# Decoder step with routed experts: first gather and last scatter by a selection matrix on the matrix engine

## The chip, the cores and the metric

One core of a Trainium2 chip runs the whole step as one program. Five engines work side by side and meet through semaphores: PE (TensorE, matrix products into the eight banks of PSUM), DVE (VectorE), ACT (ScalarE), POOL (GpSimd) and SP, which here only issues transfers. The metric is the device time of one execution in microseconds; of several runs the median counts.

## The reference, cut to what matters

Two groups of tokens, 256 of a prompt and 64 of running samples, go through two layers and a last RMS norm. The second half of the second layer is the part that changes: a router picks two of eight experts for every token, each expert is a SwiGLU of 1408 hidden columns, and the weighted sum is added to the residual.

```
logits = (h @ w_r).astype(jnp.float32) + b_r.astype(jnp.float32)
top_v, top_i = lax.top_k(logits, TOP_K)
wts = jax.nn.softmax(top_v, axis=-1)
...
for e in range(N_EXPERTS):
    out = out + gate[..., e:e + 1] * _swiglu(h, e_gate[e], e_up[e], e_down[e])
...
x = x + g2 * ffn
y = _rmsnorm(x, p['final_g'])
```

Everything is computed in float32. Products with weights are made in three passes of a faster format (high part by high part, high by low, low by high); small products are plain float32.

## The kernel before, in words

Activations lie transposed: 8 tiles of 128 model columns by 320 tokens (`xT` the residual, `hT` the normalised tokens). The program is in stages, in a fixed order on each engine. The ones that matter here are the last four.

**Router.** The residual is finished tile by tile, normalised by DVE and ACT, and PE makes the logits from `hT` (L2304) once the router's weights are loaded; POOL issues those loads (`router_loads`) after the whole residual is done, `x_ready` 4. PE turns the logits and the tokens into token rows; DVE ranks the tokens of each expert, and makes `Psel`, three blocks of 128 tokens by 128 slots with a one where a token has a slot (L2668). Up to 128 tokens of an expert are taken in one round; there is one round with these inputs.

**First gather.** Token rows are copied out of PSUM by ACT (L2338) and stored to DRAM by POOL (`token_rows_store`). PE works out the row number of each slot from `Psel` (L2524), DVE turns it into integers, and POOL gathers 128 rows by an indirect transfer (L2352). PE turns them (L2530), ACT and DVE split them into high and low parts (L2610, L2681), and the first weights matmul can start (L2562).

**Experts.** A loop over eight experts, on every engine one body (`each_expert`). An expert has 12 chunks of weights of 1408 KB: eight for gate and up, four for the output. SP loads chunks into a ring of four; ACT copies the high part (L334), DVE makes the low part (L2496), into three buffers that PE uses in turn; SP may load a chunk when DVE has split the one four before it. POOL gathers the next expert's rows in mid-expert, and when an expert's output `ye` (128 slots by 1024) is ready it adds those rows to `expert_sums` in DRAM by an indirect transfer (L2372). ACT may overwrite `ye` when that has landed. The last expert, too, loads and splits the first chunks of a following one, which nobody uses.

**Last sums and norm.** When the last rows are added, SP loads the sums as token rows (L2821), PE turns them (L2602), DVE applies the gate and adds them to the residual in two halves, ACT squares, PE sums the squares over columns (`last_square_sums`, L766), ACT takes the root (L627), and the output is scaled and stored.

POOL runs one list in order. Between the storing of `cv` and the router it splits out-projection weights (L324).

Of the kernel before, what the change touches and what calls it, by code (L numbers as in the profile page):

```python
# [21 lines left out]
F32 = mybir.dt.float32  # L22
F32R = mybir.dt.float32r
I32 = mybir.dt.int32
ALU = mybir.AluOpType
# [4 lines left out]
P = 128  # L30
D = 1024
# [158 lines left out]
def program(nc, ctx, a, o):  # L190
# [361 lines left out]
    class Norm:  # L552


        def __init__(self, n, layer, sc, sh, at_sq, at_hs, hi=None, lo=None, bank=5):
# [7 lines left out]
            else:  # L563
# [6 lines left out]
             4: Norm(4, None, 0, 0, n_arena - KT * T, None, bank=0)}  # L570
    first_square, y_tile = sem("first_squares"), sem("output_tile")
    first_total, last_total = sem("first_square_totals"), sem("last_square_total")
# [167 lines left out]
    def first_square_sums(pe):  # L740
# [6 lines left out]
        mm.then_inc(sums_ready, 1)  # L747

    def last_square_totals(dve):
        nm = norms[4]  # L750
        for m in range(5, KT):
            dve.wait_ge(sq_tile, KT * nm.i + m + 1)
            dve.drain()
            add = nc.vector.tensor_tensor(nm.sq[:, 4, :], nm.sq[:, 4, :], nm.sq[:, m, :], ALU.add)
        add.then_inc(last_total, 1)

    def last_square_sums(pe):
        nm = norms[4]
        pe.wait_ge(x_tile, KT * nm.i + 4)
        for m in range(5):  # L760
            if m < 4:
                pe.wait_ge(sq_tile, KT * nm.i + m + 1)
            else:
                pe.wait_ge(last_total, 1)
            for b, c in enumerate(TOKEN_BLOCKS):
                mm = nc.tensor.matmul(ps[:, nm.bank + b, 0:1], nm.sq[:, m, c:c + P], ones[:, 0:1],  # L766
                                      start=m == 0, stop=m == 4)
        mm.then_inc(sums_ready, 1)
# [1489 lines left out]
    rows_in = aE.take(D)  # L2258
    h2_store = nc.dram_tensor("token_rows", [T, D], F32).ap()
    y_store = nc.dram_tensor("expert_sums", [T + CAP, D], F32).ap()  # L2260
    aQ = Area(at_hidden)
    rw = aQ.take(KT, NE)
    rbB = aQ.take(NE)
# [17 lines left out]
    EX0, EX_DVE, EX_ACT = 2, 3, 1  # L2281
    ex_pe = Steps(sem("expert_pe"), ["rows", "rows_turned"], EX0)
# [3 lines left out]
    y_landed = [sem(f"expert_sums_landed{b}") for b in range(3)]  # L2286
    Y0_DONE = 64
# [5 lines left out]
    def router_loads(pool):  # L2293
        pool.wait_ge(x_ready, 4)
# [63 lines left out]
    def expert_pool(pool):  # L2358
        token_rows_store(pool)
        pool.wait_ge(ex_dve.sem, 2)  # L2360
        next_put_rows()
        expert_rows(pool)

        def body(e, t):
            pool.wait_ge(ex_dve.sem, ex_dve.at("rows", t))
            expert_rows(pool)
            pool.wait_ge(y_summed, 16 * t + Y0_DONE)
            pool.wait_ge(ye_done, 4 * t + 8)
# [4 lines left out]
                                         compute_op=ALU.add).then_inc(y_summed, 16)  # L2373
# [166 lines left out]
    def expert_tensor(pe):  # L2540
# [57 lines left out]
        for n in range(3):  # L2598
            rows = P if n < 2 else TS
            pe.wait_ge(y_landed[n], 16)  # L2600
            for q in range(KT):
                mm = nc.tensor.transpose(ps[:, q, n * P:n * P + rows], h2_rows[0:rows, n, q * P:q * P + P],  # L2602
                                         ident[0:rows, 0:rows])
                if n == 2 and q % 4 == 3:
                    mm.then_inc(last_pe, 1)
# [492 lines left out]
```

## Time and profile before

| | |
|---|---|
| median of 3 runs | 1466.07 us (1461.1 to 1471.56) |
| the profiled execution's own time | 1465.97 us |
| its span | 1464.3 us |
| mean granted PE clock | 0.935 of full speed |
| PE busy | 1293.6 us, 88% of the span |
| DVE, ACT, POOL busy | 889.1, 630.2, 213.2 us |
| DMA | 337.42 MB, mean 230 GB/s |

The span is the profiled stretch from the first to the last instruction. Busy time says how long an engine had an instruction under way, not how well it was used. The last stage of the span, from 1400 on, has PE busy for 36.73 of 64.30 us, the hundred before for 99.20 of 100.

### The profile page before, as it was taken

The page shows a single profiled execution, that of the slowest core. Times are in us where ns is not written, and L with a number is a line of the kernel's source. Part 1 is how long each engine was busy: PE and PEld are TensorE (multiplying, and loading weights), DVE is VectorE, ACT ScalarE, POOL GpSimd, SP SyncE. Part 2 cuts the span into 40 slices and gives each one's busy share as a digit, 9 for nine tenths or more (in the row PEclk, how much of TensorE's full clock was granted, in tenths as well). Part 3 has the DMA queues.
Part 4 walks back from the last instruction along what each step waited for, and adds up shares of the span by engine and source line. Part 5 has one row for each costly group of instructions (what it writes and reads, how often), then busy time and mean ns, then how long its engine had stood idle before and what let it go on. Part 6 is the DMA issues. An engine that isn't in the chain of part 4 may idle for free.

```text
span 1464.3 us, 29124 instructions
## 1 busy us (share of the span) xinstructions
PE 1293.6 (88%) x11885; PEld 1160.4 (79%) x11885; DVE 889.1 (61%) x1189; ACT 630.2 (43%) x689; POOL 213.2 (15%) x165
## 2 busy tenths in 40 slices
PE   4899799757787889999988989985999999999993
PEld 2788554346675679999988989983999999999992
DVE  2565733474335455553655585574788888888882
ACT  1454222322231133333222053334777777777761
POOL 1000134100000100001642030341120011111010
PEclk9999989889887989999998999996999999999995
DMA  8566699534223344444434333354899999999994
GB/s 332 207 227 225 235 387 392 199 126 195 118 118 148 115 168 164 158 145 163 154 116 182 131 115 105 140 211 157 303 365 352 384 370 345 360 374 361 358 373 139
DMA packets 52974, 337.42 MB, mean 230 GB/s; under 512 B 6528, under 2 KB 6672, under 8 KB 23632
## 3 DMA queue, kind: packets, MB, share of 16 engines
q1 hardware_dynamic: 42416, 296.52, 53.3%
q0 software_dynamic: 10464, 39.53, 7.9%
q8 instruction: 73, 1.20, 0.3%
q14 instruction: 21, 0.17, 0.0%
HBM read 324.30 MB, written 11.73 MB: 229 GB/s over the span
## 4 chain that ended last, share of the span: by engine, by line
PE 46%; issue 34%; DVE 7%; DMA 4%; POOLq 3%; ACT 2%; POOL 2%; DVEq 1%; SPq 1%; ACTq 0%
PE ps L345 28%; PE ps L357 2%; PE ps L507 2%; DMA ring<-in_w_mod 2%; POOLq L2351 1%; PE ps L1687 1%; PE ps L1679 1%; POOLq L2370 1%; PE ps L1104 1%; POOL arena L2352 1%; PE ps L1779 1%; DMA expert_sums<-arena,row_table 1%; DMA arena<-in_cache_k 1%; DMA arena<-in_cache_v 1%; PE ps L2084 1%
## 5 line engine op out<-in xcount | busy, mean ns | idle before, releaser
L2496 DVE TENSOR_TENSOR wexp<-ring,wexp 128x2816 fp32r<-128x2816 f32 x98 | 300.8, 3089 | 49.3 <-ACT wexp L334 49.2
L334 ACT ACTIVATE wexp<-ring 128x2816 fp32r<-128x2816 f32 x98 | 249.5, 2554 | 24.8 <-DMA ring<-in_exp_w 15.5
L345 PE MATMUL ps<-hx_hi,wsplit 128*128 128x320 f32 x1088 | 250.9, 315 | 5.1 <-DVE hx_lo L691 2.6
L345 PEld LDWEIGHTS ps<-hx_hi,wsplit 128*128 128x128 f32 x1088 | 185.3, 190 | 13.9 <-issue 9.6
L2562 PE MATMUL ps<-wexp,xg_hi 128*128 128x352 f32 x512 | 169.1, 330 | 3.6 <-DVE xg_lo L2681 2.7
L334 ACT ACTIVATE wsplit<-ring 128x2048 fp32r<-128x2048 f32 (+1 forms) x60 | 119.7, 1994 | 117.1 <-PE ps L345 77.5
L345 PE MATMUL ps<-hx_lo,wsplit 128*128 128x320 f32 x544 | 169.2, 311 | 0.0
L2564 PE MATMUL ps<-wexp,xg_lo 128*128 128x352 f32 x512 | 165.3, 323 | 0.0
L2563 PE MATMUL ps<-wexp,xg_hi 128*128 128x352 f32 x512 | 165.2, 323 | 0.0
L324 POOL TENSOR_TENSOR wsplit<-ring,wsplit 128x2048 fp32r<-128x2048 f32 (+1 forms) x16 | 86.2, 5389 | 347.1 <-ACT wsplit L334 347.1
L345 PE MATMUL ps<-wexp,he_hi 128*128 128x256 f32 x704 | 128.6, 285 | 0.0
L345 PEld LDWEIGHTS ps<-wexp,he_hi 128*128 128x128 f32 x704 | 109.7, 192 | 0.0
L345 PEld LDWEIGHTS ps<-hx_lo,wsplit 128*128 128x128 f32 x544 | 103.3, 190 | 0.0
L2562 PEld LDWEIGHTS ps<-wexp,xg_hi 128*128 128x128 f32 x512 | 96.9, 189 | 8.0 <-issue 8.0
L345 PE MATMUL ps<-wexp,he_lo 128*128 128x256 f32 x352 | 99.8, 284 | 0.0
L2563 PEld LDWEIGHTS ps<-wexp,xg_hi 128*128 128x128 f32 x512 | 97.3, 190 | 0.0
L2564 PEld LDWEIGHTS ps<-wexp,xg_lo 128*128 128x128 f32 x512 | 96.8, 189 | 0.0
L345 PE MATMUL ps<-hid_hi,wsplit 128*128 128x320 f32 x352 | 77.7, 310 | 2.2 <-issue 2.2
L345 PE MATMUL ps<-wsplit,gx_hi 128*128 128x256 f32 (+1 forms) x384 | 70.4, 286 | 7.3 <-DVE gx_lo L691 5.9
L586 DVE TENSOR_TENSOR arena<-arena 128x320 f32<-128x320 f32 x18 | 63.6, 3533 | 21.6 <-ACT arena L613 21.6
L357 PE MATMUL ps<-ring,cT 128*32 128x256 f32 x768 | 55.5, 438 | 23.3 <-DMA ring<-in_w_mod 17.2
L345 PEld LDWEIGHTS ps<-wexp,he_lo 128*128 128x128 f32 x352 | 67.6, 192 | 0.0
(411 smaller groups left out, 2304.2 us busy)
## 6 DMA issues: line engine op xcount, KB each, us to landing
ring<-in_exp_w SPq DMA_DIRECT2D x102, 1408.0 KB, 8.5
ring<-in_w_mod SPq DMA_DIRECT2D x48, 1024.0 KB, 7.8
ring<-in_ffn_gu SPq DMA_DIRECT2D x22, 1024.0 KB, 4.8
arena<-in_cache_k SPq DMA_DIRECT2D x64, 256.0 KB, 6.1
arena<-in_cache_v POOLq DMA_DIRECT2D x64, 256.0 KB, 5.7
ring<-in_w_in_o SPq DMA_DIRECT2D x16, 1024.0 KB, 4.9
ring<-in_w_in_e SPq DMA_DIRECT2D x13, 1024.0 KB, 5.0
ring<-in_ffn_down SPq DMA_DIRECT2D x8, 1408.0 KB, 5.9
```

What stands on the lines that cost most here:

```text
L324: eng.tensor_tensor(lo, slot_view(g0, k, kt, n), hi.bitcast(F32), ALU.subtract).then_inc(lo_ready, 1)
L334: return nc.scalar.activation(out, in_, ACT.Copy)
L345: mm = nc.tensor.matmul(out, u, v, start=first and p == 0, stop=last and p == 2)
L357: mm = nc.tensor.matmul(ps[32 * c:32 * c + 32, bank, 0:2 * P], cT[:, 2 * k + q, :], w[:, q, 256 * c:256 * c + 256], start=k + q == 0, stop ...
L507: mm = nc.tensor.matmul(ps[:, pbank(G_OUT_E, c) + t, 0:T], w[:, q, t * P:t * P + P], mixT[:, q, :], start=q == 0, stop=q == KT - 1)
L586: nc.vector.tensor_tensor(nm.total, nm.total, nm.sq[:, m - 1, :], ALU.add).then_inc(total_tile, 1)
L1104: nc.tensor.matmul(ps[32 * j:32 * j + 32, 2 * par + hf, :], Qs[par][:, j, :], Kp[par][:, 4 * hf:4 * hf + 4, j, :], start=True, stop=True)
L1679: last = mm_(ps[r, 4 + h, at + x * RC:at + x * RC + w], PM[r, g, lhs, :], PM[r, g, r0:r1, :].rearrange("p a s -> p (a s)"), start=True, st ...
L2496: eng.tensor_tensor(lo, ring[:, expert_slot(j), :], hi.bitcast(F32), ALU.subtract).then_inc(lo_exp, 1)
L2562: nc.tensor.matmul(out, xg_hi[:, q, :], hi[:, q, :], start=q == 0, stop=False)
L2563: nc.tensor.matmul(out, xg_hi[:, q, :], lo[:, q, :], start=False, stop=False)
L2564: mm = nc.tensor.matmul(out, xg_lo[:, q, :], hi[:, q, :], start=False, stop=q == KT - 1)
```

## The change

Six things are changed.

1. The first expert's rows are not gathered. PE multiplies the token rows, still on chip, with `Psel`: for each of 8 column tiles, three float32 matmuls (one per block of tokens) give the 128 slots transposed, in two halves, each with its own semaphore step; ACT and DVE split a half at a time. Row numbers come behind that, in bank 5.
2. Each pass of POOL's loop adds the rows of the expert before (the first adds zeros to spare rows), and then gathers for the next one.
3. After its loop POOL loads the sums of the first seven experts as token rows, while PE is still in the last expert, and writes which slot belongs to which token. PE turns the sums, tile by tile, and on top of each tile in PSUM it adds the last expert's `ye` times a matrix `token_is` of slots by tokens, which DVE makes after its loop. DVE finishes the residual tile by tile and adds up the squares as it goes, and the norm's sums are made as in the other norms.
4. The router's loads, and the zeroing of `expert_sums` (from a tile of zeros, in one transfer of 1792 pieces), are issued before POOL splits the out-projection's weights.
5. ACT loads the table of the exponential before it works on the norm's tiles, and splits chunk 1 of the first expert behind the router's work; DVE likewise.
6. SP no longer loads the sums.

```
@@ router_loads
-        pool.wait_ge(x_ready, 4)
+        pool.wait_ge(h_ready, 3)
+        nc.gpsimd.memset(zeros, 0.0)
+        pool.drain()
+        pool.dma_start(y_store.rearrange("a b -> (a b)").rearrange("(p x c) -> p x c", p=P, c=2 * P),
+                       zeros.unsqueeze(1).to_broadcast([P, (T + CAP) * D // (2 * P * P), 2 * P])
+                       ).then_inc(y_summed, 16)
@@ expert_pool
-        pool.wait_ge(ex_dve.sem, 2)
-        next_put_rows()
-        expert_rows(pool)
+        pool.wait_ge(first_rows, 1)
+        nc.gpsimd.tensor_tensor(put_next, spare_id, zero_id, ALU.add)
+        pool.drain()
         def body(e, t):
-            pool.wait_ge(ex_dve.sem, ex_dve.at("rows", t))
-            expert_rows(pool)
             pool.wait_ge(y_summed, 16 * t + Y0_DONE)
-            pool.wait_ge(ye_done, 4 * t + 8)
+            pool.wait_ge(ye_done, 4 * t + 4)
...
+            pool.wait_ge(ex_dve.sem, ex_dve.at("rows", t))
+            expert_rows(pool)
         each_expert(pool, body)
+        n = pool.value_load(rounds_i[0:1, 0:1], min_val=1, max_val=3)
+        pool.wait_ge(y_summed, n * (16 * NE) + Y0_DONE)
+        nc.gpsimd.tensor_tensor(put_at, put_next, zero_id, ALU.add)
+        for b in range(3):
+            rows = P if b < 2 else TS
+            pool.dma_start(h2_rows[0:rows, b, :], y_store[b * P:b * P + rows, :]).then_inc(y_landed, 16)
...
+        nc.gpsimd.tensor_tensor(slot_ids[:, 4:7], slot_ids[:, 1:4], slot_ids[:, 0:1].to_broadcast([P, 3]),
+                                ALU.add).then_inc(slots_numbered, 1)
@@ experts_zero
-        for r in range(0, T + CAP, P):
-            n = min(P, T + CAP - r)
-            pool.dma_start(y_store[r:r + n, :], ye[0:n, :]).then_inc(y_summed, 16)
+    def first_tokens():
+        for half in range(2):
+            for q in range(4 * half, 4 * half + 4):
+                for n in range(3):
+                    rows = P if n < 2 else TS
+                    mm = nc.tensor.matmul(ps[:, 6 + half, (q % 4) * CAP:(q % 4) * CAP + CAP],
+                                          h2_rows[0:rows, n, q * P:q * P + P],
+                                          Psel[0:rows, n, :].bitcast(F32), start=n == 0, stop=n == 2)
+            mm.then_inc(ex_pe.sem, 1)
@@ expert_tensor
-        expert_row_ids(0)
-        pe.wait_ge(ex_dve.sem, 2)
-        pe.wait_ge(rows_landed, 16)
-        turn_rows()
+        first_tokens()
+        expert_row_ids(0, FIRST_BANK)
...
+        pe.wait_ge(y_landed, 48)
+        for q in range(KT + 4):
+            if q == 2:
+                pe.wait_ge(ex_dve.sem, n_all * (3 * NE) + EX_DVE)
+            if 4 <= q < KT:
+                pe.wait_ge(ye_done, n_all * (4 * NE) + (q - 3))
+            if q < KT:
+                for n in range(3):
+                    rows = P if n < 2 else TS
+                    nc.tensor.matmul(ps[:, last_bank(q), n * P:n * P + rows], h2_rows[0:rows, n, q * P:q * P + P],
+                                     ident[0:rows, 0:rows], start=n == 0, stop=False, is_transpose=True)
+            x = q - 4
+            if x == 0:
+                pe.wait_ge(slots_known, 1)
+            if x >= 0:
+                nc.tensor.matmul(ps[:, last_bank(x), 0:T], ye[:, x * P:x * P + P], token_is, start=False,
+                                 stop=True).then_inc(last_pe, 1)
@@ expert_scalar
-        act.wait_ge(rt_dve.sem, rt_dve.at("rounds"))
-        act.wait_ge(ex_pe.sem, 2)
-        tokens_hi_scalar()
+        for half in range(2):
+            act.wait_ge(ex_pe.sem, half + 1)
+            nc.scalar.activation(xg_hi[:, 4 * half:4 * half + 4, :].rearrange("p k c -> p (k c)"),
+                                 ps[:, 6 + half, :], ACT.Copy).then_inc(ex_act.sem, 1)
+        act.wait_ge(first_rows, 1)
@@ expert_vector, after the loop
-        dve.drain().then_inc(last_ye, 1)
-        for half in range(2):
...
+        dve.wait_ge(slots_numbered, 1)
+        for b in range(3):
+            rows = P if b < 2 else TS
+            last = nc.vector.tensor_scalar(token_is[:, b * P:b * P + rows], cst["iota"][:, 0:rows],
+                                           slot_ids[:, 4 + b:5 + b], ones[:, 0:1], ALU.is_equal, ALU.mult)
+        last.then_inc(slots_known, 1)
+        nm = norms[4]
+        for m in range(KT):
+            dve.wait_ge(last_pe, m + 1)
...
+            nc.vector.tensor_tensor(gtmp[:, :].rearrange(bs, s=DS), sums[:, TP:T].rearrange(bs, s=DS),
+                                    modT[:, 1, G2 + m, 1:NC_].unsqueeze(2).to_broadcast([P, NB, DS]), ALU.mult)
+            nc.vector.scalar_tensor_tensor(x[:, 0:TP], sums[:, 0:TP], modT[:, 1, G2 + m, 0:1], x[:, 0:TP],
+                                           ALU.mult, ALU.add)
             dve.drain()
...
+            nc.vector.tensor_tensor(x[:, TP:T], x[:, TP:T], gtmp[:, :], ALU.add).then_inc(x_tile, 1)
+            if m >= 2:
+                dve.wait_ge(sq_tile, KT * nm.i + m)
+                nc.vector.tensor_tensor(nm.total, nm.total, nm.sq[:, m - 1, :], ALU.add).then_inc(total_tile, 1)
+            dve.drain()
@@ the blocks of POOL, ACT and PE
         pool.dma_start(o["cv"], vtk[0:TS, 2, :]).then_inc(kv_stored, 16)
+        router_loads(pool)
         pool.wait_ge(lo_ready, S_OUT_O + 2)
...
-        router_loads(pool)
         experts_zero(pool)
...
+        nc.scalar.activation(small[:, 46:47], eps, ACT.Exp)
         high_scalar(act, norms[3])
+        router_scalar(act)
         expert_hi(act, 1, 0)
-        nc.scalar.activation(small[:, 46:47], eps, ACT.Exp)
-        router_scalar(act)
         expert_scalar(act)
...
-        last_square_sums(pe)
+        square_sums(pe, norms[4])
```

PE between the router and the first expert, before (`arena` holds token rows and router data, `tokens_to_slots` is `Psel`; the numbers behind the names are rows by columns):

```order
L2524 MATMUL ps<-arena,tokens_to_slots 128x3 [waits token_rows_copied,expert_dve]
L2524 MATMUL ps<-arena,tokens_to_slots 128x3 x2
L2530 MATMUL ps<-consts,arena 128x128 [waits expert_rows_landed,expert_dve]
L2530 MATMUL ps<-consts,arena 128x128 x7
L2449 TENSOR_LOAD rounds_i [waits router_dve]
```

The same place in the changed program:

```order
L2538 MATMUL ps<-tokens_to_slots,arena 128x128 [waits token_rows_copied,expert_dve]
L2538 MATMUL ps<-tokens_to_slots,arena 128x128 x23
L2523 MATMUL ps<-arena,tokens_to_slots 128x3 x3
L2451 TENSOR_LOAD rounds_i [waits router_dve]
L2451 ISA x2
```

The wait for landed rows is gone from PE; 24 float32 matmuls of 128 columns stand where 8 turns stood, and the row numbers come after them.

POOL from the storing of `cv` to the store of the token rows, in the changed program (`row_table` holds integer row numbers):

```order
L2897 DMA out_cv<-arena 64x2048 [waits v_ready_sample]
L2281 MEMSET arena 128x256 [waits h_ready]
L2283 DMA expert_sums<-arena 1792x1x256
L2286 DMA arena<-in_router_w 128x64
L2287 DMA arena<-in_router_b 128x8
L324 TENSOR_TENSOR wsplit<-ring,wsplit 128x2048 [waits weights_hi,weights_lo]
L324 TENSOR_TENSOR wsplit<-ring,wsplit 128x2048 [waits weights_hi] x5
L2516 MEMSET arena 128x1024 [waits x_ready,shift_rows_stored,outputs_stored]
L2517 MEMSET row_table 128x1
L2337 DMA token_rows<-arena 128x1024 [waits token_rows_copied] x2
```

Rows L2281 to L2287 stood, as two loads and four stores, behind the six L324; they are now in front of them.

DVE after its last expert, in the changed program:

```order
L2764 TENSOR_SCALAR arena<-arena 128x27
L2455 REGISTER_ALU
L2455 COMPARE_AND_BRANCH
L2770 TENSOR_SCALAR arena<-consts,arena,ones 128x128 [waits slots_numbered]
L2770 TENSOR_SCALAR arena<-consts,arena,ones 128x128
L2770 TENSOR_SCALAR arena<-consts,arena,ones 128x64
L2779 TENSOR_TENSOR gtmp<-ps,modT 128x64 [waits expert_sums_turned]
L2781 SCALAR_TENSOR_TENSOR xT<-ps,modT,xT 128x256
L2784 TENSOR_TENSOR xT<-xT,gtmp 128x64
```

The three rows L2770 are new and PE waits for them; the three after them come once per tile, where one wait per four tiles stood.

## Rows read from the trace of the kernel before

**Rows 1.** The page's first line:

```profile
span 1464.3 us, 29124 instructions
```

**Rows 2.** Windows: length, busy PE, PEld, DVE, ACT, POOL, then PEclk, DMA share, GB/s:

```profile
1300.00:1400.00 100.00, 99.20 (x695) 97.46 (x694) 84.17 (x55) 76.49 (x57) 14.61 (x10) 1.00 0.96 365
...
1405.00:1410.00 5.00, 4.71 (x36) 4.46 (x36) 2.66 (x5) 3.42 (x4) 0.00 (x0) 1.00 1.01 421
```

**Rows 3.** The chain that ended last, behind the last expert: start, length, engine, line:

```profile
1425.47 1.62 POOLq L2370
1428.00 10.79 DMA expert_sums<-arena,row_table
1438.81 3.47 DMA arena<-expert_sums
...
1449.42 5.65 PE ps L766 x30
```

**Rows 4.** Timeline of the router, PE, ACT, DVE: start, length, operation, [idle before, releaser]:

```profile
990.26 5.85 PE L2304 MATMUL ps<-hT,arena 128*8 128x320 f32 x16 [3.74 <-DMA arena<-in_router_b]
996.62 0.32 PE L2310 MATMUL ps<-consts,arena 8*128 8x8 f32 x3 [0.52 <-ACT arena L2332]
...
987.90 1.70 ACT L649 ACTIVATE hT<-hT,modT 128x256 f32<-128x256 f32 x4 [3.93 <-DVE hT L680]
...
994.47 3.09 DVE L2496 TENSOR_TENSOR wexp<-ring,wexp 128x2816 fp32r<-128x2816 f32 x1 [1.99 <-ACT wexp L334]
```

**Rows 5.** Timeline from the selection matrix to the first weights matmul, DVE, PE, ACT:

```profile
1003.04 0.86 DVE L2668 TENSOR_SCALAR tokens_to_slots<-consts,arena 128x128 fp32r<-128x128 f32 x3
...
1014.89 1.94 PE L2530 MATMUL ps<-consts,arena 128*128 128x128 f32 x8 [9.41 <-DMA arena<-token_rows,row_table]
...
1017.99 1.22 DVE L2681 TENSOR_TENSOR xg_lo<-ps,xg_hi 128x1024 fp32r<-128x1024 f32 x1 [11.95 <-ACT xg_hi L2610]
...
1018.22 1.28 ACT L334 ACT_TABLE_LOAD   x1 [0.26 <-issue]
1019.51 2.55 ACT L334 ACTIVATE wexp<-ring 128x2816 fp32r<-128x2816 f32 x1
...
1019.58 0.63 PE L2562 MATMUL ps<-wexp,xg_hi 128*128 128x352 f32 x1 [2.75 <-DVE xg_lo L2681]
```

**Rows 6.** Windows around the first expert's start and after the last matmul (PEclk third from last):

```profile
1020.00:1025.00 5.00, 5.00 (x22) 5.00 (x22) 2.90 (x1) 3.35 (x2) 0.00 (x0) 0.62 0.00 0
...
1429.00:1430.00 1.00, 0.00 (x0) 0.00 (x0) 0.00 (x0) 0.00 (x0) 0.59 (x1) 0.99 0.78 214
```

**Rows 7.** PE's float32 matmuls: one burst of the timeline, then groups by shape (busy, mean ns):

```profile
871.30 1.22 PE L2084 MATMUL ps<-hT,arena 128*128 128x128 f32 x4
...
L2084 PE MATMUL ps<-hT,arena 128*128 128x128 f32 x64 | 11.7, 308 | 3.9 <-POOL arena L2206 3.9
...
L507 PE MATMUL ps<-hT,ring 128*128 128x320 f32 x128 | 37.0, 454 | 0.0
```

**Rows 8.** Timeline of DVE at one residual tile of the out-projection:

```profile
975.35 0.49 DVE L586 TENSOR_TENSOR arena<-arena 128x320 f32<-128x320 f32 x1 [0.22 <-ACT arena L613]
...
980.96 0.48 DVE L597 SCALAR_TENSOR_TENSOR xT<-ps,modT,xT 128x256 f32<-128x256 f32 x1 [2.12 <-PE ps L345]
981.36 0.21 DVE L599 TENSOR_TENSOR gtmp<-ps,modT 128x64 f32<-128x64 f32 x1
981.67 0.22 DVE L604 TENSOR_TENSOR xT<-xT,gtmp 128x64 f32<-128x64 f32 x1
```

**Rows 9.** Timeline after the last expert, DVE and ACT:

```profile
1427.16 0.18 DVE L2735 TENSOR_SCALAR arena<-arena 128x27 f32<-128x27 f32 x1
...
1455.09 0.26 ACT L627 ACTIVATE small<-ps,small 128x3 f32<-128x3 f32 x1 [1.53 <-PE ps L766]
```

**Rows 10.** Timeline of POOL around the moved loads:

```profile
933.52 4.66 POOL L324 TENSOR_TENSOR wsplit<-ring,wsplit 128x2048 fp32r<-128x2048 f32 x1 [55.26 <-ACT wsplit L334]
...
990.89 2.12 POOL L2519 DMA_DIRECT2D expert_sums<-arena  x4 [5.95 <-issue]
```

More of the change, by code:

```diff
@@ L2258, in program @@
     rows_in = aE.take(D)
+    token_is = aE.take(T)
+    slot_ids = aE.take(7)
+    assert aE.at <= n_arena - KT * T
+    aR0 = Area(at_lnv + EC // P * T)
+    rw = aR0.take(KT, NE)
+    rbB = aR0.take(NE)
+    zeros = aR0.take(2 * P)
     h2_store = nc.dram_tensor("token_rows", [T, D], F32).ap()
@@ L2285, in program @@
     y_summed, put_taken = sem("expert_sums_added"), sem("expert_rows_taken")
-    y_landed = [sem(f"expert_sums_landed{b}") for b in range(3)]
-    Y0_DONE = 64
+    first_rows = sem("first_expert_rows")
+    y_landed, slots_known = sem("expert_sums_landed"), sem("slots_by_token")
+    slots_numbered = sem("slots_numbered")
+    Y0_DONE = 16
     silu_e, hid_e = sem("expert_silu"), sem("expert_hidden")
@@ L2593, in body, with last_bank @@
                     pe.wait_ge(ex_dve.sem, ex_dve.at("rows", t))
-                    pe.wait_ge(rows_landed, 16 * t + 32)
+                    pe.wait_ge(rows_landed, 16 * t + 16)
                     turn_rows()
         each_expert(pe, body)
-        pe.wait_ge(last_ye, 2)
[L2598 to L2605, printed above, removed]
-    last_ye, last_pe = sem("last_ye"), sem("expert_sums_turned")
+        n_all = pe.value_load(rounds_i[0:1, 0:1], min_val=1, max_val=3)
+        pe.wait_ge(y_landed, 48)
[15 more added lines that the diff above has]
+                                 stop=True).then_inc(last_pe, 1)
+    last_pe = sem("expert_sums_turned")
+    def last_bank(q):
+        return (q + 4) % 8
     def tokens_hi_scalar():
@@ L2702, in expert_vector @@
         dve.drain().then_inc(hid_e, 2)
-        tokens_lo_vector(dve, EX_ACT)
+        for half in range(2):
+            dve.wait_ge(ex_act.sem, half + 1)
+            flat = xg_hi[:, 4 * half:4 * half + 4, :].rearrange("p k c -> p (k c)")
+            nc.vector.tensor_tensor(xg_lo[:, 4 * half:4 * half + 4, :].rearrange("p k c -> p (k c)"),
+                                    ps[:, 6 + half, :], flat.bitcast(F32), ALU.subtract
+                                    ).then_inc(ex_dve.sem, 1)
+        dve.wait_ge(ex_pe.sem, EX_PE)
+        rows_vector(dve, FIRST_BANK, first_rows)
         def body(e, t):
@@ L2817, in load_weights @@
             sp.wait_ge(landed[expert_slot(j)], 16 * expert_use(j, n * NE))
-        sp.wait_ge(y_summed, n * (16 * NE) + Y0_DONE)
-        for b in range(3):
-            rows = P if b < 2 else TS
-            sp.dma_start(h2_rows[0:rows, b, :], y_store[b * P:b * P + rows, :]).then_inc(y_landed[b], 16)
     CONST_LOADS = [
```

74 lines of the change are left out of this document (22 added, 52 removed).

## The prediction, made before the changed kernel had run

> **What bounds the kernel now.** I read the windows first, then the chain that ended last, then the timelines at the two places that the chain names, and last the groups by shape for prices. The profiled execution took 1465.97 us for a span of 1464.3 [rows 1], so 1.7 us lie around the span; the median of the runs, 1466.07, is the same to 0.1, and I sum against the profiled one. A difference under 1%, 14.7 us, counts as no change here.
>
> In the expert loop PE is busy for 99.2 of 100 us while DVE has 84 and ACT 76 [rows 2]. Each expert's time is PE's, and no edit here takes a matmul out of the loop. The transfers are close behind, at 0.96 of their engines. What can be won lies in front of the loop and behind it, where PE waits. In front: the first router matmul waits 3.74 us for a load of the router [rows 4], and the turning of the first expert's rows waits 9.41 us for the gather [rows 5]. Behind: POOL is released by the last output at 1425.47, the adding transfer takes 10.79 us, the load of the sums 3.47, and the root of the last norm comes at 1455.09 [rows 3, 9]. That is 29.6 us with hardly any arithmetic in it.
>
> **Router loads.** They go out some 50 us earlier, so the logits start when the first tile is ready: ACT's four tiles take 1.70 from 987.90, the first is there at 988.3 [rows 4]. That is 1.9 us before 990.26. The second four tiles keep their time, so I take 1.4 of it. DVE had a weights split of 3.09 from 994.47 to 997.56 in front of the logits, which PE had begun to turn at 996.62, a turn of 0.32 [rows 4]; with that split behind the router DVE starts about 0.5 earlier. ACT's table of the exponential is loaded while it waits those 3.93 us for DVE, at no cost; without that cover it would cost the 1.28 of a table load [rows 4, 5]. Sum: **1.9 us won** (0.5 to 2.5).
>
> On POOL the loads and the zeroing now stand ahead of six splits. POOL sat idle for 55.26 us before the first of them [rows 10]; four transfers of at most 128 rows cost it 2.12 us to issue, so 4 ns a row, and 1792 pieces at that price are 7.5 us. The idle time covers this seven times over.
>
> **First expert.** From the finished selection matrix (1003.04 + 0.86 = 1003.90) to the first weights matmul at 1019.58 pass 15.7 us [rows 5]. In their place come 24 float32 matmuls. A float32 product leaves two records (the router's eight show as x16 in [rows 4]), so 48 records. A burst at half the clock took 1.22 for four, 0.30 each; the whole group of that shape 11.7 for 64, 0.18 each [rows 7], and I take 0.17 for those at full clock, since the mean holds slow ones too. When PE started the first expert the clock was at half (1.2 GHz): 0.62 over 1020 to 1025 means that it came up near 1023.8, 4.2 us after the start [rows 6]. I let the new matmuls start the same way: 14 records at 0.30, 34 at 0.17, together 10.0. Behind the last one come half an ACT copy and half a DVE split. A whole one of DVE's takes 1.22, so I estimate 0.65 each, and 0.1 for each handover; from DVE's end, 1019.21, to PE's start went 0.37 [rows 5]. Sum 11.9, so **3.8 us won**. All at half clock it is 14.4 + 1.9 = 16.3, a loss of 0.6; all at full clock 8.2 + 1.9 = 10.1, a gain of 5.6. I take the mixture because it is how the nearest start went. The row numbers and the spare-row scatter come beside this or after it; they have a whole expert's time.
>
> **First chunks.** Before, the first 4.2 us of weights matmuls ran at half clock and lost 2.1. Now PE has been at work for ten microseconds by then. Part comes back as a wait: ACT now waits for the row numbers, then a table load (1.28) and a split (2.55), then DVE's split (3.09): 6.9 us [rows 4, 5]. Two chunks are 48 records, which at the loop's 695 in 100 us [rows 2] last 6.9 as well. Chunk 2 is just in time; the ones after it, which need the same two engines, are perhaps half a microsecond late. **1.4 won**, between 0 and 2.1.
>
> **The loop.** The same gathers and scatters run at the same places of an expert: POOL's list only begins one scatter earlier. The eighth scatter moves from the end, where it was bare, to the start, where the transfers stood still from 1020 to 1025 [rows 6]. New in the loop is the load of 1.31 MB of sums in the last expert. At 421 GB/s [rows 2] that is 3.1 us of the transfers' time while the ring is at work; I take 1.0 us of lateness for the last splits (0 to 3.1), because chunks wait in the ring before they are needed. Cost 0 elsewhere: PE has three buffers of split weights ahead.
>
> **The end.** DVE's last instruction in the loop starts at 1427.16 [rows 9], late because it still splits the next expert's first chunks; this wait takes the place of the one removed. Then it makes `token_is`, three operations as for `Psel`, 0.86 [rows 5]: 1428.4 with 0.2 for the loop's end, 1429.4 with the lateness above. By then PE has turned the first tiles. Its first selection product is 128x320 in float32: two records of 0.289 (37.0 by 128, [rows 7]), so 1430.1. Then DVE paces: per tile 0.48, 0.21 and 0.22, from 980.96 to 981.89 or 0.93, and from the third tile on 0.49 for the total [rows 8]. Two tiles of 0.95 and six of 1.43 make 10.5: 1440.6. PE's own step, three turns and 0.58, is about 1.0 and stays ahead at full clock, which was still granted four microseconds after the last output, 1425.47 to 1429.5 [rows 3, 6]. The sums for the norm take 12 records of the kind that took 5.65 for 30 [rows 3], 2.3 us: the root starts at 1442.9 instead of 1455.09. From there nothing changes. **12.2 won**. Bounds: 14 without the lateness and with quicker sums; 8.5 with 3.1 of lateness and 1.5 more where PE's step at half clock is longer than DVE's.
>
> **Sum.** 1.9 + 3.8 + 1.4 + 12.2 = 19.3 us; 1465.97 - 19.3 = 1446.7. The ends of all terms together give 8.4 and 24.2, or 1457.6 and 1441.8.
>
> **Rival 1: the weights stream sets the loop, 1452.** The transfers are at 0.96 with 365 GB/s [rows 2]. If they and not PE set the pace, an earlier start counts only as far as the stream starts earlier. It restarts with the split of chunk 2: before at 1019.51 + 2.55 + 3.09 = 1025.2 [rows 4, 5], now about 6.9 us behind the half tiles, near 1021.3, so 3.9 instead of the 7.1 of the first three terms; and the sums cost 1.31 MB at 365 GB/s, 3.6 instead of 1.0. That leaves 19.3 - 3.2 - 2.6 = 13.5, or 1452.5. Against it: PE has no gaps, and 1405 to 1410 ran at 421 GB/s, so 365 is not a ceiling. The Trainium skill (DMA: Bandwidth & Descriptors, "Where 436 GB/s comes from") says that HBM, at about 358 GB/s for a core, is what limits loads from HBM; by that rule the loop already stands at the limit and this rival would be the forecast. The trace differs where it shows 421 GB/s over 5 us, and the measurement decides. Chance 0.16.
>
> **Rival 2: the clock stays at half for the new work, 1454.** First expert -0.6 instead of 3.8, first chunks 0, tail 1.5 less: 19.3 - 4.4 - 1.4 - 1.5 = 12.0, 1454. For it: short bursts with waits between them precede each place. Against it: ten microseconds of unbroken work. If only one of the two places is hit, it is 1448 to 1452. Chance 0.08.
>
> **Rival 3: slower, through POOL's zeroing.** One transfer of 1792 pieces stands ahead of POOL's six splits. If POOL needs more than 55.26/1792 = 31 ns to issue a piece, the first split is late by the rest, PE waits for it, and the kernel loses that. To end slower than before it must eat 19.3 us more: 74.6 us, 42 ns a piece. The rows show 4 ns for direct rows [rows 10]. Chance 0.03; at 50 ns it would be 90 us of issuing, 34 late, and 1481.
>
> That the change does not do what it says would need a wait that still hangs on a DRAM trip in front of the first chunk or behind the last; the order of the instructions shows none on PE at the start, and at the end the seventh expert's scatter starts a whole expert early, 50.7 us (1019.58 to 1425.47 by eight), and it and the load of the sums take 14.3 [rows 3]. I give it 0.02, inside the middle case below.
>
> **Numbers.** Forecast 0.72, at 1446.7. The range reaches 1440.5 on the good side, a little beyond the sum of good ends because the runs before lay 10 us apart, and 1455 on the other, which takes in rivals 1 and 2. Faster by over 1% is below 1451.4: nearly all of the forecast case and a quarter of the first two rivals, 0.75. Within 1%: most of these rivals, 0.21. Slower 0.04.
>
> **What would show it.** Logits start near 988.4 with no wait on a load. Between the selection matrix and the first weights matmul 12 us, with 48 records of L2538 and a granted clock that rises within them. First weights matmul near 1013.9; if the clock is at half there, term 3 is wrong. PE at 99% in the loop and the last output near 1418.4; if it lies later than 1421, rival 1 is at work, and ACT's waits for the ring will have grown. Behind the loop: `token_is` 3 to 4 us after the last output, DVE without pauses for about 10.5 us, the root about 17.5 us after the last output. A pause of DVE before each tile would say that PE sets the pace, and a late `token_is` that POOL's numbers or the last splits do. What would make the forecast wrong altogether is a stall inside the loop: it is paid eight times, and 2.4 us an expert eat everything.

## The result, and the profile after

The changed kernel takes 1460.09 us in the median of 20 runs (1454.73 to 1472.45), the kernel before 1470.21 on the same chip. The medians lie 10.1 us apart; the ratio of the runs is 0.9939, with a 95% interval of 0.9922 to 0.9957, which is about 9 us. That is half of the 19.3 I forecast. The time lies outside my range of 1440.5 to 1455, in the case "within 1%", which I had given 0.21. The profiled execution has a span of 1455.9 us. PE's busy time is 20 us higher than before; the new matmuls alone are busy for 14.33.

The page's first lines:

```profile
span 1455.9 us, 29242 instructions
...
PE 1313.6 (90%) x11923; PEld 1171.8 (80%) x11923; DVE 892.4 (61%) x1208; ACT 631.1 (43%) x690; POOL 217.9 (15%) x170
```

PE's timeline at the first expert answers to [rows 4, 5] (start, length, operation, idle time before and its releaser):

```profile
992.56 6.86 PE L2295 MATMUL ps<-hT,arena 128*8 128x320 f32 x16 [2.04 <-ACT hT L649]
...
1006.76 14.33 PE L2538 MATMUL ps<-tokens_to_slots,arena 128*128 128x128 f32 x48 [0.97 <-DVE tokens_to_slots L2690]
1021.03 1.53 PE L2523 MATMUL ps<-arena,tokens_to_slots 128*128 128x3 f32 x6
1022.80 0.63 PE L2571 MATMUL ps<-wexp,xg_hi 128*128 128x352 f32 x1 [0.24 <-issue]
...
1027.63 0.49 PE L2572 MATMUL ps<-wexp,xg_hi 128*128 128x352 f32 x1
...
1028.19 0.32 PE L2571 MATMUL ps<-wexp,xg_hi 128*128 128x352 f32 x1
```

The logits wait for ACT's tile and no longer for a load. The 48 records are there, at 0.30 us each; I had 10.0 us for them. The weights matmuls behind them still begin at 0.49 and reach 0.32 only at 1028.19. The windows say why (third column from the end is the granted clock):

```profile
1006.00:1008.00 2.00, 1.24 (x7) 0.90 (x7) 1.78 (x12) 0.59 (x1) 0.00 (x0) 0.92 0.81 236
1008.00:1012.00 4.00, 4.00 (x13) 3.10 (x14) 2.78 (x1) 0.00 (x0) 0.00 (x0) 0.50 0.15 26
1012.00:1018.00 6.00, 6.00 (x21) 4.65 (x21) 0.69 (x1) 0.60 (x1) 0.00 (x0) 0.50 0.56 223
1018.00:1023.00 5.00, 4.76 (x18) 3.79 (x17) 1.02 (x4) 0.60 (x1) 0.00 (x0) 0.50 0.00 0
1023.00:1028.00 5.00, 5.00 (x18) 5.00 (x19) 0.11 (x1) 3.59 (x2) 2.20 (x4) 0.50 0.02 5
1028.00:1032.00 4.00, 4.00 (x26) 4.00 (x25) 3.09 (x1) 3.97 (x4) 0.08 (x1) 0.98 0.82 131
```

At 0.92 from 1006 to 1008, the clock was still up when the new work began at 1006.76; PE had been busy for only 1.07 of the 3.66 us before it. The clock fell to its lower level, 1.2 GHz, within the first microsecond or so of the new work and stayed there to its end, with PE busy without a break, and for five microseconds of the weights matmuls as well.

Behind the last expert, DVE's timeline answers to [rows 8, 9]:

```profile
1427.78 3.09 DVE L2498 TENSOR_TENSOR wexp<-ring,wexp 128x2816 fp32r<-128x2816 f32 x1 [1.19 <-ACT wexp L334]
...
1431.41 0.83 DVE L2770 TENSOR_SCALAR arena<-consts,arena,ones 128x128 f32<-128x128 f32 x3 [0.25 <-issue]
1433.13 0.23 DVE L2779 TENSOR_TENSOR gtmp<-ps,modT 128x64 f32<-128x64 f32 x1 [0.90 <-PE ps L2622]
...
1434.29 0.22 DVE L2779 TENSOR_TENSOR gtmp<-ps,modT 128x64 f32<-128x64 f32 x1 [0.24 <-PE ps L2622]
...
1443.34 0.49 DVE L2787 TENSOR_TENSOR arena<-arena 128x320 f32<-128x320 f32 x1
```

DVE begins `token_is` 3.0 us after the end of the last loop matmul (1428.42), the tiles take 10.7 us, and the root (ACT L627, 1446.64) follows 18.2 us after the last loop matmul instead of 30.2. PE and DVE wait for no transfer in it.

The loop's row stands as in [rows 2]:

```profile
1300.00:1400.00 100.00, 99.20 (x693) 97.46 (x693) 83.98 (x54) 76.35 (x57) 13.79 (x10) 1.00 0.95 362
```

I cut the span at the same five places in each profile: start of DVE's last residual tile (L597), end of the selection matrix, first weights matmul of the experts, end of their last matmul, root. The kernel before and the changed one were each profiled again; the table gives microseconds worked out from the timelines, with the experiments that come below. The last column is not the sum of the four before it: it runs on from the root to the end.

| kernel | residual to selection | to first weights matmul | to last matmul | to root | tile L597 to span's end |
|---|---|---|---|---|---|
| before | 22.94 | 15.68 | 405.34 | 30.17 | 483.3 |
| before_again | 24.34 | 12.48 | 406.16 | 31.03 | 483.2 |
| after | 21.03 | 16.09 | 405.62 | 18.22 | 470.2 |
| after_again | 21.11 | 16.03 | 406.06 | 21.01 | 473.4 |
| after_third | 21.60 | 16.28 | 407.19 | 21.65 | 475.9 |
| u_first | 20.92 | 16.99 | 405.04 | 21.05 | 473.3 |
| tail_only | 23.96 | 16.69 | 405.62 | 20.39 | 475.9 |
| d_double | 21.00 | 31.10 | 405.42 | 20.24 | 487.0 |
| rows | 20.91 | 11.44 | 406.28 | 22.01 | 469.8 |
| rows_warm | 21.87 | 9.80 | 404.94 | 20.53 | 466.4 |
| w_warm | 20.92 | 10.28 | 404.94 | 17.88 | 463.2 |
| w_warm2 | 20.93 | 10.43 | 404.83 | 20.42 | 465.9 |
| tail_busy | 21.02 | 16.13 | 406.73 | 18.78 | 471.9 |
| w_all | 21.72 | 10.43 | 404.53 | 18.72 | 464.6 |

### The profile page after: what moved, and what is told of

Read it like the earlier page. It is cut to its first block, busy times and chain, and to the rows that moved or that the text cites. A ratio compares the mean times of both kernels' runs of the same rounds, so it can differ in the third digit from the quotient of the medians.

```text
span 1455.9 us, 29242 instructions
## 1 busy us (share of the span) xinstructions
PE 1313.6 (90%) x11923; PEld 1171.8 (80%) x11923; DVE 892.4 (61%) x1208; ACT 631.1 (43%) x690; POOL 217.9 (15%) x170
## 4 chain that ended last, share of the span: by engine, by line
PE 73%; issue 9%; DVE 8%; DMA 4%; ACT 3%; DVEq 1%; POOL 1%; POOLq 0%; SPq 0%; ACTq 0%
PE ps L345 35%; PE ps L2571 5%; PE ps L2573 5%; PE ps L2572 5%; PE ps L357 2%; PE ps L507 2%; DMA ring<-in_w_mod 1%; PE ps L1083 1%; PE ps L2538 1%; PE ps L1658 1%; PE ps L1666 1%; PE ps L1122 1%; PE ps L1758 1%; ACT wexp L334 1%; ACT wsplit L334 1%
## 5 line engine op out<-in xcount | busy, mean ns | idle before, releaser
L345 PEld LDWEIGHTS ps<-hx_hi,wsplit 128*128 128x128 f32 x1088 | 185.1, 189 | 14.2 <-issue 9.2
L324 POOL TENSOR_TENSOR wsplit<-ring,wsplit 128x2048 fp32r<-128x2048 f32 (+1 forms) x16 | 86.4, 5399 | 339.6 <-ACT wsplit L334 339.6
L357 PE MATMUL ps<-ring,cT 128*32 128x256 f32 x768 | 56.5, 444 | 22.4 <-DMA ring<-in_w_mod 16.3
```

The costliest lines, as they stand in the source:

```text
L324: eng.tensor_tensor(lo, slot_view(g0, k, kt, n), hi.bitcast(F32), ALU.subtract).then_inc(lo_ready, 1)
L345: mm = nc.tensor.matmul(out, u, v, start=first and p == 0, stop=last and p == 2)
L357: mm = nc.tensor.matmul(ps[32 * c:32 * c + 32, bank, 0:2 * P], cT[:, 2 * k + q, :], w[:, q, 256 * c:256 * c + 256], start=k + q == 0, stop ...
```

## The experiments

**The two kernels again**, unedited: `after_again`, `before_again`, and later `after_third`.

> The changed kernel once more, nothing edited. Theory A (the stages that the change does not touch vary between executions, and the gain stands wholly behind the last residual tile): the first v_norm operation on POOL, 856.13 us in the profile of before and 860.75 in that of after, falls anywhere between or near these, and from the last residual tile (DVE L597) to the end of the span pass about 470 us, 13 fewer than the 483.3 of before. Rival B (the changed program runs the untouched stages slower, by its layout or its earlier loads): the early mark stays near 860.7, 4 to 5 us late, in every kernel built on the changed one, so that the gain by the clock on the wall is about 9 us (ratio 0.994) though the changed stage wins 13.

> The kernel before once more, nothing edited. Theory A (early stages vary between executions): the early mark on POOL comes anywhere from 855 to 862 us. Rival B (the changed program is slower there): it comes at 856 plus or minus 1, and 483 us pass from the last residual tile to the end of the span.

> The changed kernel once more, nothing edited, for a third sample beside the three with idle matmuls. Theory: 470 to 474 us from the last residual tile to the end of the span, about 10 us less than the 483 of before; the end takes 18 us if the granted clock stays at 1.00 there, 20 to 22 if it falls. Rival (the spread of the end has another cause): 20 us or more with the clock at 1.00 throughout.

Measured: 1459.74 us (ratio 0.9932, 0.9906 to 0.9958) and 1458.69 (0.9926, 0.9901 to 0.995). POOL's early mark came at 856.1 and 861.0 in the two profiles of before, at 860.8, 866.7 and 852.0 in those of the changed kernel. Theory A holds: the stages that the change does not touch move by up to 15 us between executions, and the 4.7 us by which the first profile of after was late there say nothing. From the last residual tile on, the means are 483.3 and 473.2: 10.1 us won, as the medians say. The first profile alone, with 13.1, was a good one of its kind; its end took 18.2 where the other two took 21.0 and 21.7. The 475.9 of `after_third` lies beyond the 470 to 474 that I expected; 1.3 us of it are in the second expert, which took 51.78 there.

**The first gather put back** (`u_first`), and **the tail alone** (`tail_only`, which has the late router loads as well):

```diff
...
-        first_tokens()
         expert_row_ids(0, FIRST_BANK)
+        pe.wait_ge(ex_dve.sem, 2)
+        pe.wait_ge(rows_landed, 16)
+        turn_rows()
...
```

> The first expert's rows come again by the gather from DRAM and are turned by PE, as before the change; the rest is the changed kernel. Theory (the new float32 products ran wholly at half clock, so that the selection matrix to the first weights matmul took 16.1 us against 15.7, and the first chunks start at half clock either way): no change against the changed kernel, within 1 us; 15.5 to 16 us in that stretch. Rival (my forecast's terms, 3.8 plus 1.4 us, were won there and lost again by something else, such as the split of chunk 1 that stands behind the router now): 4 to 5 us slower than the changed kernel.

> The first expert's gather from DRAM and the late loads of the router's weights are both put back; the earlier adding transfers, the selection product behind the last expert and the early zeroing stay. Theory (the end won nearly all): 11 to 12 us less than the kernel before from the last residual tile to the end of the span, so 1.5 to 2 us slower than the changed kernel, the first router matmul again held by its loads. Rival (the router loads are hidden anyway, and what differed was the execution): equal to the changed kernel within 0.5 us.

Measured: 1462.46 us (0.9954, 0.9926 to 0.9982) and 1463.63 (0.9952, 0.9926 to 0.9979), against 1459.74 for the changed kernel beside them. The intervals overlap widely, so the runs decide neither for "no change" nor for a gain of 4 to 5 us from the new matmuls; the profiles show no such gain. Selection to first weights matmul takes 17.0 and 16.7 us with the gather here, 15.7 and 12.5 in the two profiles of before, and 16.0 to 16.3 in those of the changed kernel. The gather itself is uneven. In the second profile of before PE waited for it 6.85 us, not 9.41:

```profile
1010.15 0.92 PE L2524 MATMUL ps<-arena,tokens_to_slots 128*128 128x3 f32 x6 [0.97 <-DVE tokens_to_slots L2668]
1017.91 1.94 PE L2530 MATMUL ps<-consts,arena 128*128 128x128 f32 x8 [6.85 <-DMA arena<-token_rows,row_table]
```

In `u_first` and `tail_only` it was 10.98 and 11.11. So [rows 5] was one draw from 6.9 to 11.1. The router's loads are worth 2 to 3 us: 23.96 in `tail_only` against 20.9 to 21.9. From the last residual tile on `tail_only` has 7.4 us less than before, where I expected 11 to 12: its gather was one of the slow ones, and its end, with the clock down for part of it, took 20.39.

**The new matmuls twice** (`d_double`): `first_tokens()` is called two times, and only the second call signals.

> The 48 records that gather the first expert's rows are run twice over, the first result overwritten. Theory 1 (the clock needs longer than these 14 us of work to come up): the second 48 take less, down to 8.2 us, and the granted clock rises within them. Theory 2 (narrow float32 products never raise it): 28.7 us at 0.50, and the clock rises only some 5 us into the weights matmuls, as it did.

PE's timeline, then two windows over it:

```profile
1010.20 29.34 PE L2538 MATMUL ps<-tokens_to_slots,arena 128*128 128x128 f32 x96 [0.97 <-DVE tokens_to_slots L2692]
```

```profile
1012.00:1025.00 13.00, 13.00 (x43) 9.86 (x43) 2.21 (x1) 0.00 (x0) 0.00 (x0) 0.50 0.31 111
1025.00:1039.00 14.00, 14.00 (x47) 10.64 (x46) 0.69 (x1) 0.60 (x1) 0.00 (x0) 0.50 0.00 1
```

Busy for 27 of 27 us, and the clock at 0.50 throughout (1478.05 us, one run). Theory 2: in this form this work did not bring the clock up in 29 us.

**PE kept at work before them** (`w_warm`; `keep_busy(n)` issues n matmuls of 352 columns on weights that are already split, into a PSUM bank that nobody reads):

```diff
+        pe.wait_ge(h2_row, 1)
+        pe.wait_ge(lo_exp, 1)
+        keep_busy(8)
         pe.wait_ge(rt_dve.sem, rt_dve.at("gate"))
...
     def expert_tensor(pe):
+        keep_busy(5)
         pe.wait_ge(ex_dve.sem, 1)
```

> 13 weights matmuls of 352 columns whose result nobody reads are put where PE waits: 8 behind the turning of the token rows, 5 behind the totals. Nothing else is changed. Theory 1 (the 48 records took 0.30 us each because the granted clock was 0.50, and it was 0.50 because PE had been mostly idle just before): with the clock up at their start they take about 0.17 each, 8.2 us instead of 14.3, and the first chunk runs at full clock, 6 to 8 us won over the changed kernel. Theory 2 (narrow float32 products let the clock fall whatever came before them): they start at full clock and fall to half within a few us, 1 us won or less. Rival (loading the weights sets 0.30 us a record, not the clock): 14.3 us at a granted clock of 1.0.

PE's timeline and windows:

```profile
1001.34 8.52 PE L2541 MATMUL ps<-tokens_to_slots,arena 128*128 128x128 f32 x48
1011.56 0.40 PE L2580 MATMUL ps<-wexp,xg_hi 128*128 128x352 f32 x1 [0.85 <-DVE xg_lo L2737]
```

```profile
1001.30:1004.00 2.70, 2.66 (x16) 2.15 (x16) 2.48 (x9) 0.00 (x0) 0.00 (x0) 1.00 0.33 82
1004.00:1007.00 3.00, 3.00 (x19) 2.31 (x18) 2.04 (x2) 0.60 (x1) 0.00 (x0) 1.00 0.24 45
1007.00:1010.00 3.00, 3.00 (x19) 2.28 (x18) 0.00 (x0) 0.10 (x1) 0.00 (x0) 1.00 0.98 406
...
1011.50:1015.00 3.50, 3.44 (x13) 3.47 (x14) 0.14 (x2) 2.06 (x2) 0.67 (x4) 0.57 0.03 7
```

The same 48 records take 8.52 us when the clock is up as they begin, and it stays up to their end. Theory 1 is right for the matmuls: the stretch falls from 16.1 to 10.3. Both other readings are out: it is not the loading of operands (0.18 a record now), and this work does not by itself let the clock fall (1.00 to its end, 8.5 us). The first chunk did run at half: PE idled 0.85 us ahead of it, and the clock fell right behind. Time 1449.68 us, 0.9901 (0.987 to 0.9932) of the kernel before in the same call, where the changed kernel itself did not run; its intervals elsewhere (0.9922 to 0.9957, 0.9906 to 0.9958, 0.9901 to 0.995) overlap this one. That it beats the changed kernel rests on the profiles: 463.2 against 470.2 to 475.9.

**And kept at work behind them too** (`w_warm2`): `keep_busy(6)` behind the row numbers.

> The 13 weights matmuls that nobody reads stay ahead of the first expert, and 6 more stand between the row numbers and the first weights matmul, where PE idled 0.85 us. Theory (that idle time is what let the clock fall 0.4 us into the first chunk): the first chunk runs at 1.00, 2 us won over the 13 alone, and 9 to 10 us from the selection matrix to the first weights matmul, since the six fit the gap. Rival (the first chunks fall to half whatever stands before them): no gain, or 0.5 us lost to the six.

PE's timeline and one window:

```profile
1010.64 1.23 PE L2557 MATMUL ps<-wexp 128*128 128x352 f32 x6
1011.71 0.32 PE L2581 MATMUL ps<-wexp,xg_hi 128*128 128x352 f32 x1
...
1020.04 0.42 PE L2581 MATMUL ps<-wexp,xg_hi 128*128 128x352 f32 x1 [0.49 <-DVE wexp L2501]
```

```profile
1013.00:1015.00 2.00, 2.00 (x14) 2.00 (x14) 0.00 (x0) 1.99 (x2) 0.49 (x3) 1.00 0.01 4
```

The first chunk now runs at 1.00, and 8.3 us in, PE waits 0.49 us for the third chunk's split, the wait that I had put behind this gain. The first expert takes 50.99 us; in the three profiles of the changed kernel it took 52.2 to 52.5, in `w_warm` 51.6. So of the 2 us expected over `w_warm` 0.6 came in this place. The runs (1451.81 us, 0.9877, 0.9846 to 0.9908) do not tell the two apart: they were made on different chips, and the intervals overlap.

**Operands exchanged** (`rows`), and both (`rows_warm`, with the 13 idle matmuls of `w_warm`): `Psel` is loaded and the token rows stream by, then ACT copies and PE turns them.

```diff
...
-                    mm = nc.tensor.matmul(ps[:, 6 + half, (q % 4) * CAP:(q % 4) * CAP + CAP],
-                                          h2_rows[0:rows, n, q * P:q * P + P],
-                                          Psel[0:rows, n, :].bitcast(F32), start=n == 0, stop=n == 2)
+                mm = nc.tensor.matmul(ps[:, 2 + half, :], Psel[0:rows, n, :].bitcast(F32),
+                                      h2_rows[0:rows, n, half * 512:half * 512 + 512],
+                                      start=n == 0, stop=n == 2)
...
```

> The first expert's rows are gathered with the operands of the product exchanged: the selection matrix is loaded, and 512 columns of the token rows stream by, 6 products (12 records) instead of 24 (48), then a copy to SBUF by ACT and 8 turns by PE. Theory 1 (wide products raise the clock as the router's 320 columns and the weights' 352 did within 5 us, narrow ones do not): at half clock 0.86 us a record and 0.46 from the rise on, 8 us, and from the selection matrix to the first weights matmul 11 to 12 us instead of 16.1; the first chunk at full clock; 4 to 6 us won over the changed kernel. Rival (float32 products do not raise it at all in this place): 10.3 us of products, 14 to 15 us in the stretch, 1 to 2 us won.

> Both edits together: the idle matmuls that keep PE busy, and the exchanged operands. Theory 1 (the clock alone sets it): 12 records at 0.46, 5.5 us; then copy, turns, half copy and half split: about 9 us from the selection matrix to the first weights matmul, and full clock in the first chunk; 7 to 9 us won over the changed kernel. Theory 2 (the clock falls anyway at this place): no better than the exchanged operands alone, within 0.5 us.

PE's timeline and windows of `rows`:

```profile
1004.65 7.66 PE L2538 MATMUL ps<-arena,tokens_to_slots 128*128 128x512 f32 x12 [0.97 <-DVE tokens_to_slots L2700]
...
1016.04 0.63 PE L2577 MATMUL ps<-wexp,xg_hi 128*128 128x352 f32 x1 [1.86 <-DVE xg_lo L2738]
```

```profile
1004.60:1007.00 2.40, 2.35 (x3) 0.97 (x4) 2.18 (x10) 0.00 (x0) 0.00 (x0) 0.57 0.39 96
1007.00:1010.00 3.00, 3.00 (x6) 0.89 (x5) 1.67 (x1) 0.60 (x1) 0.00 (x0) 0.77 0.23 41
1010.00:1012.40 2.40, 2.40 (x7) 0.65 (x5) 0.00 (x0) 0.06 (x1) 0.00 (x0) 1.00 0.84 338
...
1014.20:1016.00 1.80, 0.00 (x0) 0.00 (x0) 1.52 (x5) 0.67 (x2) 0.00 (x0) 0.78 0.00 0
1016.00:1020.00 4.00, 3.96 (x14) 3.99 (x15) 0.12 (x1) 2.58 (x2) 1.19 (x4) 0.50 0.01 2
```

With the same sum of the same values in 512-column pieces the clock came up while it ran, where it did not for 96 records of 128 columns; 11.4 us instead of 16.1, as theory 1 had it. The edit changes more than the number of columns: the operand that is loaded and the one that streams by change places, and there are fewer loads. Which of these matters was not tested. Its gain on the first chunk is missing: PE waits 1.86 us for the split, and the clock is down again.

In `rows_warm` the stretch took 9.8 us, near the 9 expected, but the same wait stood ahead of the first chunk, and its matmuls fell back to half clock 1.5 us in, where full clock was expected:

```profile
1017.21 0.40 PE L2586 MATMUL ps<-wexp,xg_hi 128*128 128x352 f32 x1 [1.86 <-DVE xg_lo L2747]
...
1018.73 0.49 PE L2586 MATMUL ps<-wexp,xg_hi 128*128 128x352 f32 x1
```

Times 1455.22 us (0.9921, 0.9895 to 0.9948) and, with PE kept at work, 1453.44 (0.9904, 0.9879 to 0.9928). Both intervals overlap those of the changed kernel, so the 4 to 6 and 7 to 9 us expected are not shown by the runs; the profiles have 469.8 and 466.4 from the last residual tile on, against 473.2.

**PE kept at work at the end** (`tail_busy`: 8 idle matmuls ahead of the wait for the slots), and all three sets (`w_all`):

```diff
             if x == 0:
+                pe.wait_ge(ye_done, n_all * (4 * NE) + 2)
+                w = expert_flat(N_EXP - 1)[0]
+                for i in range(8):
+                    nc.tensor.matmul(ps[:, 1, 0:FCOL], w[:, 0:P], w[:, i * P:i * P + FCOL], start=True, stop=True)
                 pe.wait_ge(slots_known, 1)
```

> The changed kernel with 8 weights matmuls of 352 columns, read by nobody, put behind the last expert, between the turning of the sums' first tiles and the first product with the slots. Theory (the end takes 18 us where the granted clock stays at 1.00 behind the last matmul and 20 to 22 where it falls to half while PE waits for the slots): the clock stays up, DVE has no pauses between tiles, 17.9 to 18.5 us from the last loop matmul to the root, 1.5 to 2.5 us won over the changed kernel on the mean. Rival (DVE's last weights split sets the end: it finishes 2.2 to 3.8 us behind the last matmul): the spread stays, 18 to 22 us with the time of that split, nothing won.

> All three sets of idle matmuls, 13 and 6 ahead of the first weights matmul and 8 behind the last. Theory (the clock is what the change's two places lacked): from the last residual tile to the end of the span 461 to 462 us against the 470 to 473 of the changed kernel and the 483 of before; ratio to the kernel before 0.985 to 0.988. Rival (what is won in front is lost behind, where the weights stream sets the pace): 466 us or more, no better than the 13 alone.

PE's first product with the slots in `after_third`, where the end took 21.7 us, and the windows behind the last expert there:

```profile
1426.73 1.43 PE L2622 MATMUL ps<-arena 128*128 128x320 f32 x2 [2.09 <-DVE arena L2770]
```

```profile
1422.00:1426.00 4.00, 2.64 (x15) 1.49 (x13) 3.42 (x3) 0.55 (x2) 0.00 (x0) 0.99 1.00 422
1426.00:1430.00 4.00, 3.27 (x7) 1.86 (x8) 1.52 (x6) 0.47 (x1) 0.00 (x0) 0.50 1.01 428
1430.00:1434.00 4.00, 4.00 (x13) 2.37 (x12) 2.30 (x9) 0.94 (x2) 0.00 (x0) 0.66 0.38 153
```

and in `tail_busy`, where it took 18.8:

```profile
1434.00:1438.00 4.00, 3.79 (x18) 2.23 (x16) 2.46 (x10) 0.79 (x2) 0.00 (x0) 1.00 1.02 428
1438.00:1442.00 4.00, 3.17 (x12) 1.95 (x11) 3.59 (x12) 1.43 (x4) 0.00 (x0) 1.00 0.40 162
```

In `after_third` PE waited 2.09 us for the slots, its clock fell, and DVE then paused 1.17 us ahead of a tile. In `tail_busy` and `w_all` DVE began the slots 3.5 us after the last loop matmul, later than the 3.0 of the first profile of after, the clock stayed up, and the end took 18.8 and 18.7. Theory and rival are each right in part. In the four profiles that keep full clock through PE's products with the slots (`after`, `w_warm`, `tail_busy`, `w_all`) the root comes 15.2 us after DVE begins the slots, whether it begins 2.7 or 3.5 us after the last matmul: a late split counts in full. In the eight others, where the clock fell on the way, it comes 16.6 to 17.7 us after. Of the 3.4 us between the ends of `after` and `after_third`, 0.9 are the later split and 2.5 the clock. The runs do not show the 2 us expected: `tail_busy` 1461.4 (0.9932, 0.9906 to 0.9957) beside 1458.69 for the changed kernel. `w_all` takes 1451.17, 0.987 (0.9839 to 0.99) of before, its interval just below that of the changed kernel beside it. From the last residual tile on it has 464.6 us, between the 461 to 462 of its theory and the 466 of its rival. It beats both kernels, and `w_warm2` with the matmuls in front alone is as fast; that the eight at the end add to it is not shown.

## Why the prediction was wrong, step by step

**Router loads: right.** 1.9 forecast; 1.9 in the first pair of profiles, 2.4 between the means. In the first pair the logits end 1.4 us sooner behind the last residual tile, and the way from them to the selection matrix is 0.5 us shorter, both as in my sum.

**First expert: the step that failed.** "I let the new matmuls start the same way: 14 records at 0.30, 34 at 0.17." All 48 ran at 0.30. The start that I copied, [rows 6], was one of weights matmuls of 352 columns; the new ones of 128 columns began with the clock still up, lost it about a microsecond in, and had not got it back when they ended, nor did twice as many in `d_double`. Forecast +3.8, measured -0.4 in the first pair; between the means -2.1, since the gather of before was cheaper once. `w_warm` shows that the clock is the cause of the missing time: the same 48 records at full clock take 8.52 us, and the stretch 10.3. Why this work did not bring the clock up, while the exchanged operands of `rows` did, stays open. The price at either clock was right: I had 16.3 us for the stretch with all at half and 10.1 with all at full, and the changed kernel took 16.1, `w_warm` 10.3.

**First chunks: failed with it.** "Now PE has been at work for ten microseconds by then." It had been, and the clock was at half all the same. Forecast +1.4, measured -0.3. With the clock up in `w_warm2` the first expert takes 50.99 us, against 51.74 and 52.55 in the two profiles of before: 0.8 to 1.6 won, so the term was about as large as I had it, under the condition that failed. The lateness of the next chunk, 0.5 us, is in it.

**The loop: right.** PE at 99.20 of 100, and 50.4 to 50.8 us for nearly every later expert in all profiles. Rival 1 is out: in `w_warm` the first weights matmul follows 5.8 us sooner upon the selection matrix, and the experts take no longer for it (404.94), so an earlier start counted in full. The sign that I had named for it, a last output later than 1421, came (1428.42) without it: the whole execution stood 4.7 us later, and the first expert had won nothing. The Trainium skill (DMA: Bandwidth & Descriptors, "Where 436 GB/s comes from") has HBM, at about 358 GB/s for a core, as the limit of loads from it; the windows of `after_third` behind the loop show 422 and 428 over 4 us each, so the measurement differs here too.

**The end: mechanism right, size at its better edge.** 12.2 forecast, 12.0 in the first pair, 10.3 between the means. What I put down as a bound, PE's step at half clock longer than DVE's, is no exception: two of the three profiles of the changed kernel have it.

**The sum.** Between the means 2.4 - 2.1 - 0.5 + 10.3 = 10.1 us, against 10.1, 11.0 and 12.3 between the medians of the three calls with the changed kernel. Rival 2, the clock at half for the new work, forecast 12.0 with its own three terms and had a chance of 0.08; it was the case that came. My error was to hold "unbroken work" for a reason that the clock would rise, though no row that I showed had it rising in work of this shape. Of the 13.4 us between my 1446.7 and the 1460.09 measured, 9.2 are this missing gain; the other 4.2 are not the change's: I summed against one execution of 1465.97 us, and the kernel before has a median of 1470.21 here. POOL's zeroing (rival 3) took 1.10 us to issue and left 48.69 us of idle time before the next split, so rival 3 did not come.

## What to carry to other kernels

Price a new stretch of PE work at the clock that a stretch of the same shape was granted from the same level, and where the trace has none, give both levels even chances. Where PE waits just ahead of a critical burst, a few matmuls like those of the loop, on data already at hand, can be worth as much as a cheaper form of the burst (`w_warm` beside `rows`); look at the granted clock in the windows before and after, and check the idle time ahead of every burst in the chain, since a gain in one place is lost again at the next pause. Where a price rests on one DRAM trip, profile it twice: this gather's wait was 6.9 to 11.1 us.

## What the runs showed of the hardware that I had not expected

- 96 records of 128x128 float32 products took 29.3 us; from 1012 to 1039 PE was busy without a break and granted 0.50. 48 of the same that began at 1.00 kept 1.00 to their end, 8.5 us. With products of 128x512 in the same place the granted clock was 0.57 in their first 2.4 us, 0.77 in the next three and 1.00 in the last (`rows`, 7.7 us).
- A pause of PE of 0.85 us ahead of the first chunk (`w_warm`), and one of 1.86 (`rows`), were each followed by half clock for the first weights matmuls, 4 and 6 us. With six matmuls in the place of the 0.85 us (`w_warm2`) the clock stayed at 1.00.
- POOL issued the three loads of the sums in 1.69 us, and its next operation, behind a drain, began 14.2 to 19.4 us later in the profiles. In each of them that is within about 0.3 us of the landing of the last of the three loads (14.4 us after its issue in `u_first`, 17.5 in the profile of after, 19.7 in `after_again`), though the operation uses nothing that they bring. In the profile of after, the slot numbers were ready at 1427.1, only 4.3 us before DVE used them:

```profile
1404.86 1.69 POOL L2371 DMA_DIRECT2D arena<-expert_sums  x3
1423.77 2.86 POOL L2373 CAST arena<-row_table 128x1 f32<-128x1 int32 x1 [17.23 <-issue]
...
1426.90 0.19 POOL L2377 TENSOR_TENSOR arena<-arena 128x3 f32<-128x3 f32 x1 [0.16 <-issue]
```
